# Summing two expert results and the residual with diagonal matrices on PE

## The diff under test

In phase 5, DVE builds ten diagonal matrices, `diag[k][c]` = identity times the coefficients of expert choice k for unit c. A new function `phase5_tensor` runs on PE: for each unit and each half of 512 channels, three matmuls accumulate in PSUM diag[0] times `fy[0]`, diag[1] times `fy[1]`, and identity times `fx`. The two scaled additions of each unit on DVE are gone. ACT's square and DVE's scaling read the sum from PSUM (`wide(c)`) instead of `fx`; the scaled result goes to `fx` as before and is stored from there. All operands of the matmuls are plain float32.

```diff
--- before.py
+++ after.py
@@ -276,6 +276,9 @@
         p5 = area(EW)
         fy = [[sb(p5, f"fy{j}_{c}", [P, D]) for c in range(UNITS)] for j in range(2)]
         fsq = sb(p5, "fsq", [P, D])
+        p5.close()
+        p5 = area(EW + 11 * D)
+        diag = [[sb(p5, f"diag{j}_{c}", [P, P]) for c in range(UNITS)] for j in range(2)]
         p5.close()
         p5 = area(AT_ML + EW)
         fx = [sb(p5, f"fx{c}", [P, D]) for c in range(UNITS)]
@@ -778,6 +781,7 @@
         f_y = [sem(f"f_y{c}") for c in range(UNITS)]
         o_kept, f_sum = sem("o_kept"), sem("f_sum")
         f_out = sem("f_out")
+        diag_set = sem("diag_set")
 
         def frames(c):
 
@@ -1543,9 +1547,9 @@
             root_table(act, 58)
             for c in range(UNITS):
                 r = frames(c)
-                act.wait_ge(f_sum, 2 * c + 2)
+                act.wait_ge(f_sum, c + 1)
                 act.wait_ge(x_square, 2 * UNITS + c)
-                act.activation(fsq[r, :], fx[c][r, :], ACT.Square, accum_out=small_sb[r, c:c + 1]).then_inc(x_square, 1)
+                act.activation(fsq[r, :], wide(c)[r, :], ACT.Square, accum_out=small_sb[r, c:c + 1]).then_inc(x_square, 1)
                 act.wait_ge(x_square, 2 * UNITS + c + 1)
                 act.activation(small_sb[r, 8 + c:9 + c], small_sb[r, c:c + 1], ACT.Sqrt, scale=1.0 / D,
                                bias=epsq[r, 1:2]).then_inc(x_root, 1)
@@ -1562,21 +1566,37 @@
             dve.wait_ge(x_root, 2 * UNITS + c + 1)
             dve.reciprocal(small_sb[r, 16 + c:17 + c], small_sb[r, 8 + c:9 + c]).then_inc(x_recip, 1)
             dve.wait_ge(x_recip, 2 * UNITS + c + 1)
-            dve.scalar_tensor_tensor(fx[c][r, :], fx[c][r, :], small_sb[r, 16 + c:17 + c], fgrow[r, :], ALU.mult,
+            dve.scalar_tensor_tensor(fx[c][r, :], wide(c)[r, :], small_sb[r, 16 + c:17 + c], fgrow[r, :], ALU.mult,
                                      ALU.mult).then_inc(x_scaled, 1)
 
         def phase5_vector(dve):
+            dve.wait_ge(e_out[0], 8 * EXPERTS)
+            dve.wait_ge(e_out[1], 8 * EXPERTS)
+            for c in range(UNITS):
+                for k in range(2):
+                    dve.tensor_scalar(diag[k][c][:, :], ident, coef[:, k, c:c + 1], None, ALU.mult)\
+                       .then_inc(diag_set, 1)
             dve.wait_ge(f_x, 16 * (UNITS + 1))
             for c in range(UNITS):
+                normed(dve, c)
+
+        def phase5_tensor(pe):
+            pe.wait_ge(f_x, 16 * (UNITS + 1))
+            for c in range(UNITS):
                 r = frames(c)
+                n = r.stop
+                if c > 1:
+                    pe.wait_ge(x_scaled, 2 * UNITS + c - 1)
+                pe.wait_ge(diag_set, 2 * c + 2)
                 for k in range(2):
-                    dve.wait_ge(f_y[c], 32)
-                    dve.scalar_tensor_tensor(fx[c][r, :], fy[k][c][r, :], coef[r, k, c:c + 1], fx[c][r, :],
-                                             ALU.mult, ALU.add).then_inc(f_sum, 1)
-                    dve.wait_ge(f_sum, 2 * c + k + 1)
-                if c > 0:
-                    normed(dve, c - 1)
-            normed(dve, UNITS - 1)
+                    pe.wait_ge(f_y[c], 32)
+                for half in range(2):
+                    cols = slice(512 * half, 512 * half + 512)
+                    out = wide(c)[r, cols]
+                    pe.matmul(out, diag[0][c][r, 0:n], fy[0][c][r, cols], start=True, stop=False)
+                    pe.matmul(out, diag[1][c][r, 0:n], fy[1][c][r, cols], start=False, stop=False)
+                    mm = pe.matmul(out, ident[r, 0:n], fx[c][r, cols], start=False, stop=True)
+                mm.then_inc(f_sum, 1)
 
 
         GDN_FIRST_ACT, GDN_FIRST_DVE = (), range(POS)
@@ -1953,6 +1973,7 @@
             phase2_tensor(pe)
             phase3_tensor(pe)
             phase4_tensor(pe)
+            phase5_tensor(pe)
 
 
 def constants():
```

## What the kernel has to compute

```python
def rmsnorm(x, g):
    xf = x.astype(jnp.float32)
    r = lax.rsqrt(jnp.mean(xf * xf, axis=-1, keepdims=True) + EPS)
    return (xf * r * g.astype(jnp.float32)).astype(x.dtype)

def hier_moe(xn, ...):
    ...
    def step(acc, xs):
        wg, wu, wd, c = xs
        hdn = jax.nn.silu(t @ wg) * (t @ wu)
        return acc + c[:, None] * (hdn @ wd).astype(jnp.float32), None
    ...

x = x + mix
x = x + hier_moe(rmsnorm(x, norm2_g[l]), ...)
...
return rmsnorm(x, final_g), ...
```

## The kernel as it stood

| | before |
|---|---|
| median of 3 runs | 1318.86 us (1317.7 to 1319.15) |
| the profiled execution | 1318.79 us, its span 1317.1 us |
| PE busy | 1167.2 us (89%) |
| DVE busy | 785.0 us (60%) |
| ACT busy | 546.3 us (41%) |
| POOL busy | 124.2 us (9%) |
| mean granted PE clock | 0.965 |

### Its profile

One profiled execution on the slowest core, in us unless ns is written; L12 is line 12 of the kernel. 1 busy time (PEld: TensorE's weight loads), 2 busy tenths in 40 slices (PEclk: granted clock), 3 DMA queues, 4 the chain that ended last, 5 costly groups with the idle time before them and its releaser, 6 DMA issues.

```text
span 1317.1 us, 20972 instructions
## 1 busy us (share of the span) xinstructions
PE 1167.2 (89%) x7926; PEld 1039.2 (79%) x7926; DVE 785.0 (60%) x954; ACT 546.3 (41%) x716; POOL 124.2 (9%) x166
## 2 busy tenths in 40 slices
PE   4999999999999999999989999980798888888870
PEld 3999999999999999999989999980555555555540
DVE  4447376474664746647465544337577777777746
ACT  4433332332323323233231322241567676777742
POOL 0021030110301203002030000004000000000003
PEclk9999999999999999999989999995899999999995
DMA  5252132221312222122202335443899999999946
GB/s 182 65 170 83 69 99 68 88 94 67 100 58 96 81 81 94 64 96 80 83 25 76 104 123 172 184 173 144 295 351 347 348 351 349 348 347 349 347 160 216
DMA packets 49993, 218.06 MB, mean 166 GB/s; under 512 B 6273, under 2 KB 8929, under 8 KB 37441
## 3 DMA queue, kind: packets, MB, share of 16 engines
q1 hardware_dynamic: 39904, 191.69, 42.2%
q0 software_dynamic: 4688, 17.66, 3.9%
q10 hardware_dynamic: 5360, 8.17, 1.7%
HBM read 191.08 MB, written 31.00 MB: 169 GB/s over the span
## 4 chain that ended last, share of the span: by engine, by line
PE 63%; DVE 9%; issue 9%; ACT 8%; POOL 6%; DMA 3%; ACTq 1%; SPq 0%; DVEq 0%; POOLq 0%
PE proj L617 21%; PE proj L1352 8%; PE wideB L1373 7%; PE proj L1002 5%; ACT ehi L1426 4%; PE wideA L386 4%; PE proj L943 3%; PE wideB L380 3%; PE wideA L1339 2%; PE small L1002 2%; POOL qg L574 1%; PE proj L1361 1%; POOL scr_rows L1807 1%; DVE hid L1501 1%; PE small L420 1%
## 5 line engine op out<-in xcount | busy, mean ns | idle before, releaser
L617 PE MATMUL proj<-xnh,whi 128*128 128x288 f32 x1152 | 346.9, 301 | 7.5 <-DVE xnl L1895 7.4
L617 PE MATMUL proj<-xnl,whi 128*128 128x288 f32 x1152 | 346.0, 300 | 0.0
L617 PE MATMUL proj<-xnh,wlo 128*128 128x288 f32 x1152 | 344.5, 299 | 0.0
L1431 DVE TENSOR_TENSOR elo<-eraw,ehi 128x4096 fp32r<-128x4096 f32 x64 | 214.4, 3352 | 64.5 <-ACT ehi L1421 64.5
L617 PEld LDWEIGHTS proj<-xnh,whi 128*128 128x128 f32 x1152 | 217.0, 188 | 8.6 <-issue 6.8
L617 PEld LDWEIGHTS proj<-xnl,whi 128*128 128x128 f32 x1152 | 217.2, 189 | 0.0
L617 PEld LDWEIGHTS proj<-xnh,wlo 128*128 128x128 f32 x1152 | 216.9, 188 | 0.2
L629 DVE TENSOR_TENSOR wlo<-wraw,whi 128x1024 fp32r<-128x1024 f32 x72 | 92.2, 1280 | 43.0 <-ACT whi L625 43.0
L1421 ACT ACTIVATE ehi<-eraw 128x4096 fp32r<-128x4096 f32 x32 | 116.1, 3630 | 1.0
L1352 PE MATMUL proj<-ehi,xbh 128*80 128x512 f32 x256 | 103.1, 403 | 4.8 <-issue 2.9
L625 ACT ACTIVATE whi<-wraw 128x1024 fp32r<-128x1024 f32 x72 | 75.8, 1053 | 67.9 <-PE proj L617 61.6
(11 more groups left out here) (316 smaller groups left out, 2132.6 us busy)
## 6 DMA issues: line engine op xcount, KB each, us to landing
wraw<-in_w_in SPq DMA_DIRECT2D x72, 512.0 KB, 3.3
eraw<-in_w_gate SPq DMA_DIRECT2D x32, 1024.0 KB, 5.8
eraw<-in_w_up SPq DMA_DIRECT2D x32, 1024.0 KB, 9.1
eraw<-in_w_down SPq DMA_DIRECT2D x32, 1024.0 KB, 9.0
wraw<-in_w_out SPq DMA_DIRECT2D x24, 512.0 KB, 3.6
xb<-scr_rows SPq DMA_DIRECT2D x32, 320.0 KB, 8.8
scr_y<-yout SPq DMA_DIRECT2D x32, 320.0 KB, 9.0
grow<-scr_row POOLq DMA_DIRECT2D x8, 640.0 KB, 4.3
```

What stands on the lines that cost most here:

```text
L617: mm = pe.matmul(out, w[:, kc, :], x[:, kc, hh * HALF:(hh + 1) * HALF], start=(j == 0), stop=(j == 23))
L1431: dve.tensor_tensor(elo[k][:, cols], eraw[k][:, cols], ehi[k][:, cols].bitcast(F32), ALU.subtract)\
```

## On the chip

Slower: a run takes 0.75% more time than it did.

| | before | after |
|---|---|---|
| median of 4 runs | 1319.01 us (1317.70 to 1320.77) | 1329.64 us (1327.28 to 1331.49) |
| ratio, after to before | | 1.0075, 95% interval 1.0062 to 1.0087 |
| the profiled execution | 1318.79 us, span 1317.1 us | 1327.28 us, span 1325.5 us |
| last block's results landed | 1285.10 us | 1283.50 us |
| from there to the end | 32.0 us | 42.0 us |

The account below looks back on a forecast made before the run. The last stage, bound by DVE before, becomes bound by PE: 1292.6 + 25 (matmuls) + 2.5 (low clock) = 1320.1 us, plus 6.45 gives a span of 1326.5; predicted 1328 us, range 1324 to 1336.

Parts of the forecast that it names:

- the stream of 30 plain fp32 matmuls of 512 columns: Last stage, after the expert blocks: PE becomes the slower server, 5.0 us a unit and 25 us for all five.
- The price of a matmul: Last stage on PE: plain fp32 gram matmuls take 416 ns for 256 columns, so 512 columns cost 0.83 us.
- normalising beside the matmuls gives back too little: Last stage: DVE took 4.05 us a unit for sums and normalising; hiding normalising cannot offset PE's 5.0 us.
- The clock: Start of PE's matmuls in the last stage: 5 us at half speed after idling, 2.5 us lost.
- The first sum: Start of the last stage's sums: the first unit's gathered rows arrive at 1292.58 us, taken as 1292.6.
- The 6.45 us from the last sum to the end: End of the last stage: square, root, reciprocal, scaling and store remain after the last sum, 6.45 us.
- The ten diagonals: Before the last stage's sums: diagonals are built while the gathers fly and cost nothing.
- no later rows would hold PE up: Last stage: the last gather is issued at 1298.34 us, and PE reaches that unit near 1314 us.
- The way to the other side: Last stage: wide matmuls stream at 0.21 us each, the last gather sets the end, about 1314 us; chance of faster 0.03.

## Review

### Why the prediction was right

The forecast was slower, 1328 us within 1324 to 1336; measured were 1329.64 us, 10.6 us above before. **The main cause is the stream of 30 plain fp32 matmuls of 512 columns, at 0.86 us each, which took 27.9 us where DVE had taken 18.1 us for its sums with the normalising between them.** That difference, 9.8 us, is nearly all of the 10.0 us by which the last stage, from the landing of the last expert rows to the end, grew (from 32.0 to 42.0 us).

- **The price of a matmul.** It was taken from another stage of the kernel before, where plain fp32 matmuls of 256 columns follow each other every 416 ns, and put at 0.83 us for 512 columns. The trace of after has 0.86 us, in two records each. The expert matmuls of the stage ahead, on operands rounded to fp32r (the program's float32r, four bytes as well), stream as many columns in 0.23 us: twelve in 2.77 us in the chain of before that ended last (start, duration, what).

```profile
1265.11 2.77 PE proj L1352 x12
```

  So a plain fp32 matmul costs 3.7 times as much on this PE. The Trainium skill (FP8 and Floating Point Precision, TensorE Precision Notes) says that true FP32 takes four passes through the array. The trace comes near that, with 3.7 times the time of fp32r. Rounded operands in this stage were not run.
- **That the stream, and not its number of steps or its hand-offs, sets the end.** With all instructions and waits kept, but only 128 of every 512 columns streamed and summed, a step took 0.22 us in place of 0.86, the last stage fell from 42.0 to 27.2 us, and the kernel took 1315.75 us. With the third matmul left out, so that the sum lacks the residual, the kernel took 1320.38 us, 9.3 us less; its stream was 8.5 us shorter, near the ten steps that were gone.
- **That normalising beside the matmuls gives back too little.** Before, DVE paid 2.6 us for a unit's sums and 1.45 us for its normalising (0.16 and 1.29 us), one after the other, so that one unit's sums start 4.03 us behind those of the unit before:

```profile
1298.60 0.16 DVE L1563 RECIPROCAL stats<-stats 128x1 f32<-128x1 f32 x1
1298.79 1.29 DVE L1565 SCALAR_TENSOR_TENSOR fx<-fx,stats,fgrow 128x1024 f32<-128x1024 f32 x1
...
1300.00 2.60 DVE L1574 SCALAR_TENSOR_TENSOR fx<-fy,coef,fx 128x1024 f32<-128x1024 f32 x2
...
1304.03 2.60 DVE L1574 SCALAR_TENSOR_TENSOR fx<-fy,coef,fx 128x1024 f32<-128x1024 f32 x2
```

  After, the normalising of a unit hides under the next unit's matmuls, but these take 6 x 0.86 = 5.2 us against 4.05 us for all of DVE's work. PE, which recorded no idle time between its first matmul and its last, set the pace, and it was slower than the one engine that had done both.
- **The clock.** PE had idled for 13 us and began at half clock. The forecast charged 5 us at half speed, 2.5 us; measured were 3.5 us and 1.7 us. With six more such matmuls run ahead of them, into a tile that nobody reads, the clock was full from the start and the 30 matmuls took 26.1 us in place of 27.9. The low clock is about a sixth of the loss, not its main cause. The size of this term was open when it was forecast: in the runs here the clock came back between 3.5 and 5.7 us after PE's first matmul.
- **The ends of the stage.** The first sum (forecast for 1292.6 us) started at 1291.30 us, because the stages ahead ended 1.6 us earlier in that execution; behind the landing of the last expert rows it came 7.8 us, against 7.5 before. The 6.45 us from the last sum to the end were 6.3. The ten diagonals took DVE 2.05 us and were done at 1285.65 us, before any gathered rows had landed, so they cost nothing. The forecast that no later rows would hold PE up came true: the last gather was issued at 1295.83 us, and PE reached its unit at 1313.79 (forecast: near 1314).
- **The way to the other side** was real, but not taken: had the matmuls streamed at a quarter of their price, the kernel was to take about 1314 us with the last gather setting the end. The run with a quarter of the columns stands in for that price: the last gather set its end, at 1315.75 us.

The sizes were a little off in both directions: the 30 matmuls take 26.1 us at full clock where 25 were forecast, 1.1 us more, and the low clock cost 1.8 us where 2.5 were forecast, 0.7 us less. That these nearly cancel, and bring the whole time within 2 us of the forecast, is luck; the way and the order of the loss are not.

### What to carry to other kernels

An elementwise scaled sum moved to an idle PE costs a stream of all its columns for each term, at the price of the data type. In plain fp32 that was 5.2 us for three terms of 1024 columns, against 2.6 us for two scaled additions on DVE. Price it by the rows of the same type elsewhere in the kernel, and compare the new engine's time for one unit with all of the old engine's time for it, for the stage then ran as a pipeline at the pace of its slower engine, 5.2 us a unit in place of 4.05. The low clock at which PE began after 13 idle us was the smaller part of the price, 1.7 us of 10.

### What the runs showed of the hardware

- A matmul with 64 rows and 64 weight columns cost as much as one with 128: the last unit's matmuls also stepped by 0.86 us, so halving the frames saved nothing on PE. The first matmul with 64, behind those with 128, took one longer step of 1.00 us.
- In the kernel after the change the granted clock came back 3.5 us after PE's first matmul, and in the run with six added matmuls, fully busy as well, 5.7 us after (1287.27 us to about 1292.9, from a mean of 0.52 over 1291 to 1293 us). In the run whose matmuls stream a quarter of the columns, which began at 1290.75 us, it stood at 0.50 over a fully busy 1292 to 1294 us, at 0.73 in the next microsecond and at 1.00 from 1295 us on (window, busy PE, PEld, DVE, ACT, POOL, then the clock):

```profile
1292.00:1294.00 2.00, 2.00 (x10) 1.74 (x10) 0.00 (x0) 0.31 (x1) 1.39 (x3) 0.50 0.95 360
1294.00:1295.00 1.00, 1.00 (x8) 1.00 (x8) 0.00 (x0) 0.97 (x3) 0.80 (x1) 0.73 1.02 406
1295.00:1297.00 2.00, 0.87 (x8) 0.68 (x8) 1.45 (x2) 1.42 (x4) 0.90 (x1) 1.00 1.00 401
```
